# Seven block products for eight in the down projections and in the long convolution's input projection

### What is the reference?

```python
def _ffn_sub(x, shift, scale, gate, g, w1, w3, w2):
    h = _rmsnorm(x, g) * (1 + scale) + shift
    return x + gate * ((jax.nn.silu(h @ w1) * (h @ w3)) @ w2)

def _hyena_mixer(h, lp):
    z = _short_conv(h @ lp['w_in'] + lp['b_in'], lp['conv_w'], lp['conv_b'])
    ...
```

### Which lines change?

In `stage_ffn` the separate down stage is gone. A new function `ffn_down` adds its instructions to the same block, behind the up part on every engine, with the seven products there too. Outputs, inputs (22 tiles, 11 to a half) and tokens are halved; a block product is made for the four output tiles of a half, one job each, and the product is the outer loop: all four jobs of `M1`, then all of `M2`, and so on. The weights come in 32 pieces of 11 x 128 x 128 (704 KB) through ten slots; each slot is named by hand, and SP's waits say when it is free. DVE makes the weight sums in the slots and the activation sums in `act_t`; ACT copies `M1`, `M5` and `M7` into `k.X`; the residual comes back in 12 pieces of 576 tokens through POOL's queue and three slots.

`stage_hyena_in` has a block of its own, with the up part's scheme on 12 pairs of output tiles. SP now stores `k.X` and the finished tiles, ACT adds the bias and makes the middle tap, DVE the outer taps. Both parts are written out without loops of the hardware.

```diff
+def ffn_down(k, A, layer, scratch, tag, act_t, prod, added, mul, n):
+    KH = FT // 2
+    PIECE = KH * 128
+    at = [WB, RK0, H0, H0 + PIECE, ..., H0 + 5 * PIECE, WB + PIECE, RK0 + PIECE]
+    b11, b12, b21, b22 = (act_t[:, KH * a:KH * a + KH, TH * b:TH * b + TH] for a in range(2) for b in range(2))
+    ORDER = ("M1", "M2", "M5", "M7", "M6", "M3", "M4")
+    right = {"M1": b11, "M2": b21, "M5": b11, "M7": b12, "M6": b11, "M3": b22, "M4": b21}
+    left = {"M1": (0, 1, 2, 3), "M2": (4, 5, 6, 7), "M5": (8, 0, 1, 2), "M7": (5, 7, 9, 0), "M6": (4, 6, 3, 8),
+            "M3": (1, 2, 5, 7), "M4": (9, 0, 4, 6)}
+    a22_at = (9, 3, 9, 3)
...
+    acc = lambda m, j: both(k.psum[:, 1024 * ((job(m, j) + 2) % 4):1024 * ((job(m, j) + 2) % 4) + 1024])[:, :, 0:TS]
+    c = lambda a, b, j: k.X[:, 4 * a + j, TH * b:TH * b + TH]
...
+    def sync(sp):
+        for j in range(4):
+            if j == 0:
+                sp.wait_ge(prod, up_done(0, "M4"))
+            elif j == 2:
+                sp.wait_ge(prod, up_done(1, "M7"))
+            fetch(0, 0, j, left["M1"][j])
+        for j in range(4):
+            if j == 1:
+                sp.wait_ge(prod, up_done(1, "M3"))
+            fetch(0, 1, j, left["M2"][j])
+        for j in range(4):
+            if j == 0:
+                sp.wait_ge(prod, up_done(1, "M4"))
+            else:
+                sp.wait_ge(done, done_at("M1", j - 1))
+            fetch(1, 0, j, left["M5"][j])
+            if j == 0:
+                sp.wait_ge(mul, 4 * n)
+            elif j == 1:
+                sp.wait_ge(done, done_at("M1", 3))
+            else:
+                sp.wait_ge(sums, s1_at(j - 2))
+            fetch(1, 1, j, a22_at[j])
...
+    def gpsimd(pool):
+        pool.wait_ge(prod, up_done(1, "M4"))
+        for n_, (a, b, j) in enumerate(xorder):
+            if n_ >= 3:
+                pool.wait_ge(x_used, n_ - 2)
+            pool.dma_start(xpiece[n_ % 3], x_d[:, 4 * a + j, TH * b:TH * b + TH]).then_inc(x_in[n_ % 3], 16)
+
+    def tensor(pe):
+        for m in ORDER:
+            for j in range(4):
...
+                for s in range(2):
+                    for kt in range(KH):
+                        mm = pe.matmul(acc(m, j)[:, s, :], slot[left[m][j]][:, kt, :], right[m][:, kt, s * TS:(s + 1) * TS],
+                                       start=(kt == 0), stop=(kt == KH - 1))
+                mm.then_inc(done, 1)
...
+    def vector(dve):
...
+        def s1(j):
+            dve.wait_ge(slot_in[left["M5"][j]], 16 * nth[M5_ + 2 * j])
+            dve.wait_ge(slot_in[a22_at[j]], 16 * nth[M5_ + 2 * j + 1])
+            tt(slot[left["M5"][j]], slot[left["M5"][j]], slot[a22_at[j]], ALU.add).then_inc(sums, 1)
...
+        for j in range(3):
+            first(j)
+        s1(0)
+        first(3)
+        dve.drain()
+        dve.wait_ge(done, done_at("M1", 3))
+        tt(b11, b12, b11, ALU.subtract).then_inc(turned, 1)
+        dve.wait_ge(done, done_at("M2", 0))
+        finish(0, 0, 0, "M2")
+        s1(1)
+        dve.wait_ge(turned, 1)
+        tt(b12, b22, b12, ALU.subtract).then_inc(turned, 1)
+        for j in range(1, 4):
+            dve.wait_ge(done, done_at("M2", j))
+            finish(0, 0, j, "M2")
+            if j < 3:
+                s1(j + 1)
+        s32(0)
+        s32(1)
+        s32(2)
+        dve.wait_ge(done, done_at("M5", 3))
+        tt(b11, b22, b11, ALU.subtract).then_inc(turned, 1)
+        s32(3)
+        dve.wait_ge(turned, 3)
+        tt(b21, b21, b11, ALU.subtract).then_inc(turned, 1)
+        for j in range(4):
+            dve.wait_ge(done, done_at("M6", j))
+            dve.wait_ge(made, made_at("M7", j))
+            tt(both(c(0, 1, j)), acc("M6", j), both(c(0, 1, j)), ALU.add).then_inc(freed, 1)
+            dve.drain()
+            tt(c(1, 0, j), c(1, 0, j), c(0, 1, j), ALU.add)
+            tt(c(0, 1, j), c(0, 1, j), c(1, 1, j), ALU.add)
+            dve.drain()
+            tt(c(1, 1, j), c(1, 1, j), c(1, 0, j), ALU.add)
+            dve.drain()
+            with_x(1, 1, j, c(1, 1, j))
+            with_x(0, 1, j, c(0, 1, j))
+            with_x(1, 0, j, c(1, 0, j))
+            s4(j)
+        for j in range(4):
+            dve.wait_ge(done, done_at("M3", j))
+            finish(0, 1, j, "M3")
+        for j in range(4):
+            dve.wait_ge(done, done_at("M4", j))
+            finish(1, 0, j, "M4")
...
-    stage_gemm(k, tag + "_down", lambda kt: act_t[:, kt, :], FT, A["ffn_w2"][layer].rearrange("(k p) n -> p k n", p=128),
-               KT, H0, evac_residual(k, layer, 1), x_from=scratch["x_d"], x_tiles=True)
...
 def stage_hyena_in(k, A, scratch, norm):
...
-    stage_gemm(k, "hz", lambda kt: k.H[:, kt, :], KT, A["hy_w_in"][0].rearrange("(k p) n -> p k n", p=128), 24, WB, evac,
-               store=lambda act, m, j: (z_d[ds(m, 1), :, :].rearrange("m p t -> (m p) t"), z[:, j, :]), after=after, norm=norm, x_to=scratch["x_d"])
+            load(0)
+            sp.dma_start(scratch["x_d"], k.at(X0, KT * T)).then_inc(x_gone, 16)
+            load(1)
+            for p in range(2, pairs):
+                sp.wait_ge(prod, prod_at(p - 2, "M4"))
+                load(p)
+                store(p - 2, 0)
+                store(p - 2, 1)
...
+            dve.wait_ge(x_gone, 16)
+            dve.wait_ge(norm.ready, 3)
+            tt(t1, h12, h11, ALU.subtract).then_inc(sums_ready, 1)
+            dve.wait_ge(sums_ready, 1)
+            tt(t2, h22, t1, ALU.subtract).then_inc(sums_ready, 1)
...
+                dve.wait_ge(prod, prod_at(p, "M4"))
+                tt(both(c21), acc(p, "M4"), both(c21), ALU.add).then_inc(added, 1)
+                outer_taps(p, 0)
+            outer_taps(pairs - 1, 1)
```

More of the change, by code:

```diff
@@ L589, in stage_ffn @@
     n = FT // 2
+    down_sync, down_gpsimd, down_tensor, down_scalar, down_vector = ffn_down(k, A, layer, scratch, tag, act_t, prod, added, mul, n)
     with nc.Block() as block:
@@ L601, in _ @@
                     sp.dma_start(slab[w], views[w][:, :, ds(off, 256)]).then_inc(slab_in[w], 16)
+            down_sync(sp)
         @block.gpsimd
@@ L618, in _ @@
                     pool.tensor_tensor(s4, a12, s2, ALU.subtract).then_inc(wsum_ready, 1)
+            down_gpsimd(pool)
         @block.tensor
@@ L654, in _ @@
                     product("M4", a22, t4)
+            down_tensor(pe)
         @block.scalar
@@ L675, in _ @@
                 act.activation(both(k.at(CB0, TH)), acc(1, "M1"), ACT.Copy).then_inc(copied, 1)
+            down_scalar(act)
         @block.vector
@@ L726, in _ @@
                     dve.drain()
-    stage_gemm(k, tag + "_down", lambda kt: act_t[:, kt, :], FT, A["ffn_w2"][layer].rearrange("(k p) n -> p k n", p=128),
-               KT, H0, evac_residual(k, layer, 1), x_from=scratch["x_d"], x_tiles=True)
+            down_vector(dve)
 def stage_out(k, A, Y, rows=None):
@@ L1837, in stage_hyena_in @@
 def stage_hyena_in(k, A, scratch, norm):
-    raw, z = k.tiles(BIG, 2, T), k.tiles(BIG + 2 * T, 2, T)
-    z_d = scratch["z_d"]
[L1842 to L1856, removed]
@@ L1858, in stage_hyena_in @@
-    stage_gemm(k, "hz", lambda kt: k.H[:, kt, :], KT, A["hy_w_in"][0].rearrange("(k p) n -> p k n", p=128), 24, WB, evac,
-               store=lambda act, m, j: (z_d[ds(m, 1), :, :].rearrange("m p t -> (m p) t"), z[:, j, :]), after=after, norm=norm, x_to=scratch["x_d"])
+    nc = k.nc
+    TH, TS = T // 2, T // 4
+    pairs = 12
+    wview = A["hy_w_in"][0].rearrange("(k p) n -> p k n", p=128)
+    raw, z = k.tiles(BIG, 4, T), k.tiles(BIG + 4 * T, 4, T)
+    z_d = scratch["z_d"]
+    slab = [k.tiles(WB + 2048 * j, KT, 256) for j in range(2)]
@@ new lines, in stage_hyena_in, with parts @@
+    wsum = [k.tiles(at, 16, 128) for at in (RK0, X0 + 6912)]
+    hsum = [k.tiles(X0 + 2304 * j, 4, TH) for j in range(3)]
+    h11, h12, h21, h22 = (k.H[:, 4 * a:4 * a + 4, TH * b:TH * (b + 1)] for a in range(2) for b in range(2))
+    t1, t2, t4, t3 = hsum[0], hsum[1], hsum[2], h12
+    ORDER = ("M1", "M2", "M6", "M5", "M7", "M3", "M4")
+    def parts(p):
+        a11, a12, a21, a22 = (slab[p % 2][:, 4 * b:4 * b + 4, 128 * a:128 * a + 128] for a in range(2) for b in range(2))
+        s1, s2, s3, s4 = (wsum[p % 2][:, 4 * j:4 * j + 4, :] for j in range(4))
+        return a11, a12, a21, a22, s1, s2, s3, s4
@@ new lines, in stage_hyena_in @@
+    both = lambda v: v.rearrange("p (s n) -> p s n", s=2)
+    out = lambda p, f, t: raw[:, 2 * (p % 2) + f, t * TH:(t + 1) * TH]
+    job = lambda p, m: 7 * p + ORDER.index(m)
+    acc = lambda p, m: both(k.psum[:, 1024 * (job(p, m) % 4):1024 * (job(p, m) % 4) + 1024])[:, :, 0:TS]
+    prod_at = lambda p, m: job(p, m) + 1
+    added_at = lambda p, m: 6 * p + ORDER.index(m)
+    step_at = lambda p, j: 2 * p + j
+    centre_at = conv_at = lambda p, f: 2 * p + f + 1
+    slab_in = [k.sem(f"hz_slab_in{j}") for j in range(2)]
```

259 lines of the change are left out of this document (added).

### What did one profiled run look like?

One profiled execution on the slowest core, in us unless ns is written; L12 is line 12 of the kernel. 1 busy time (PEld: TensorE's weight loads), 2 busy tenths in 40 slices (PEclk: granted clock), 3 DMA queues, 4 the chain that ended last, 5 costly groups with the idle time before them and its releaser, 6 DMA issues. The chain is left out here.

```text
span 5434.8 us, 72549 instructions
## 1 busy us (share of the span) xinstructions
PE 4713.4 (87%) x30080; PEld 3459.3 (64%) x30080; DVE 2392.4 (44%) x3607; ACT 886.7 (16%) x1532; POOL 307.2 (6%) x306
## 2 busy tenths in 40 slices
PE   5999799925888858899989989969997889998997
PEld 3655388815777745677765555537776457776554
DVE  6664377775677651322220023337776232222002
ACT  2000166632222220200000020002111020000001
POOL 0000100000000000111110000000000011111000
PEclk6999899967999979999999999979998999999998
DMA  4353100010000001211121112230000211111110
GB/s 147 140 195 129 35 5 7 3 65 6 1 0 0 0 3 66 74 39 39 39 71 32 32 59 74 73 109 9 35 35 27 109 66 39 39 39 66 40 37 35
DMA packets 220363, 274.04 MB, mean 50 GB/s; under 512 B 17474, under 2 KB 175531, under 8 KB 219086
## 3 DMA queue, kind: packets, MB, share of 16 engines
q1 hardware_dynamic: 206542, 208.45, 12.0%
q10 hardware_dynamic: 13408, 54.41, 2.5%
q0 software_dynamic: 288, 9.44, 0.4%
HBM read 217.62 MB, written 51.51 MB: 50 GB/s over the span
## 5 line engine op out<-in xcount | busy, mean ns | idle before, releaser
L443 PE MATMUL acc<-arena 128*128 128x384 f32 x5088 | 1665.4, 490 | 118.8 <-DMA arena<-in_ffn_w 41.7
L443 PEld LDWEIGHTS acc<-arena 128*128 128x128 f32 x5088 | 973.8, 192 | 798.0 <-issue 137.9
L640 PE MATMUL acc<-arena 128*128 128x288 f32 x4928 | 1208.2, 409 | 35.1 <-ACT arena L336 23.6
L640 PEld LDWEIGHTS acc<-arena 128*128 128x128 f32 x4928 | 943.1, 192 | 300.6 <-issue 35.9
L545 DVE SCALAR_TENSOR_TENSOR arena<-acc,arena 128x128 f32<-128x128 f32 (+3 forms) x96 | 47.5, 515 | 820.0 <-PE acc L443 820.0
L2117 PE MATMUL acc<-arena 128*128 128x256 f32 x1280 | 280.9, 380 | 5.3 <-DVE arena L2289 3.7
L2117 PEld LDWEIGHTS acc<-arena 128*128 128x128 f32 x1280 | 241.9, 190 | 40.6 <-DVE arena L2289 6.5
L1466 PE MATMUL acc<-arena 64*64 64x128 f32 (+1 forms) x3456 | 189.0, 249 | 71.5 <-DVE arena L1668 40.8
L272 DVE SCALAR_TENSOR_TENSOR arena<-arena 128x512 f32<-128x512 f32 x336 | 237.5, 748 | 13.7 <-issue 0.5
L323 ACT ACTIVATE arena<-arena 128x1152 f32<-128x1152 f32 x40 | 46.0, 1161 | 1199.7 <-PEq L400 725.5
L1076 DVE TENSOR_REDUCE arena<-acc 128x1 f32<-128x1280 f32 (+1 forms) x144 | 195.5, 1358 | 104.8 <-PE acc L1002 97.5
(11 more groups left out here) (307 smaller groups left out, 5283.0 us busy)
## 6 DMA issues: line engine op xcount, KB each, us to landing
arena<-in_ffn_w SPq DMA_DIRECT2D x44, 1024.0 KB, 5.3
arena<-in_ada_w SPq DMA_DIRECT2D x20, 2048.0 KB, 10.3
arena<-in_ffn_w SPq DMA_DIRECT2D x16, 1408.0 KB, 7.1
scratch_z_d<-arena ACTq DMA_DIRECT2D x24, 576.0 KB, 2.8
arena<-scratch_z_d SPq DMA_DIRECT2D x12, 1152.0 KB, 6.4
arena<-in_hy_w_in SPq DMA_DIRECT2D x24, 512.0 KB, 3.7
arena<-in_ab_w_in SPq DMA_DIRECT2D x22, 512.0 KB, 4.2
scratch_x_d<-arena POOLq DMA_DIRECT2D x2, 4608.0 KB, 17.5
```

Of the source, the lines that this page charges most:

```text
L443: last = pe.matmul(k.bank(tc, TC), slab[j][:, kt, :], src(kt)[:, tc * TC:(tc + 1) * TC], start=(kt == 0), stop=(kt == n_k - 1))
L640: last = pe.matmul(acc(w, m)[:, s, :], left[:, kt, :], right[:, kt, s * TS:(s + 1) * TS], start=(kt == 0), stop=(kt == 3))
```

### How fast was the old version?

| | |
|---|---|
| median of three runs | 5444.53 us |
| the profiled execution | 5436.63 us, span 5434.8 us |
| mean granted PE clock in it | 0.929 of full speed |
| PE busy | 4713.4 us, 30080 matmul records |
| DVE busy | 2392.4 us |
| L443 (`stage_gemm`), matmul | 5088 records, 1665.4 us |
| L640 (up part), matmul | 4928 records, 1208.2 us |

### Did it help?

The kernel now needs 3.0% less time.

The changed kernel takes 5277.02 us in the median of four runs (5273.86 to 5278.57), the kernel before 5443.51 us in four (5435.15 to 5449.91): a ratio of 0.9695, with a 95% interval from 0.968 to 0.971. The profiled execution of after took 5277.46 us (span 5275.7 us), 159.2 us less than that of before.

A forecast was written before the change was run, and what follows sets the result against it. PE alone was taken to set the pace within stages, with idle hand-over gaps: 64.2 + 64.5 - 1.2 + 34.5 - 2.4 = 159.6 us gained, 5277 us profiled, median near 5285 us; range 5266 to 5315.

The forecast's parts named there:

- Price of a record: Matmul records of 288 columns, priced from the up part: 0.2425 us each, so 1232 take 298.8 us per down part.
- the gap: Idle PE between up and down parts, 20.8 us plus 1.6 us at lower clock; about 22 us gained per layer.
- The convolution: Long-convolution input: 338.7 us instead of 373.2, including 12.8 us for the entry; gain 34.5 us.
- Tails: Work after the last matmul grows: 0.6 us lost per down part, 2.4 us at the convolution input.
- X pieces: Down part's twelve 288 KB loads through POOL's queue: no wait assumed, bounds 0 and 6.4 us per layer.
- rival 2: Down parts: X loads get through only between DVE's work and starve, 6.4 us per layer, 5298 us; chance 0.05.
- Code: PE's code becomes a straight line; its cost was taken as 0.
- rival 4: PE stops for new straight-line code in the three parts, 10 ns each, 76 us gone, 5361 us; chance 0.03.
- The size: Whole kernel: summed gain 159.6 us, 5277 us from the profiled execution, median after near 5285 us.
- Pieces 3 and 4: Down part's weight loads, asked for about 4 us before the last up matmul's end and needed at 21.3 us.
- rival 3: Down weight pieces come slowly: PE waits above 9.3 us each, kernel slower from 11.8, 5877 us at 18.6; chance 0.05.

The follow-up runs named there:

- the doubled product: The changed kernel with one of the seven products made twice in both down projections: 5371.39 us (0.9863).
- The four traffic kernels: Changed kernel plus same-size DRAM copies ahead of each down weight piece: one 5278.57 us, two 5299.40, three 5405.04, three for the first 24 pieces only 5413.52.
- the kernel with three copies: The changed kernel with three extra 704 KB DRAM copies ahead of every down weight piece, four times the weight traffic: 5405.04 us (0.9923).
- the entry experiment: The changed kernel with POOL's second weight sums waiting for DVE's four activation sums at the three seven-product entries: 5277.86 us (0.9681).

### Why was the prediction right?

- *Price of a record, 0.2425 us.* 0.2426 by the doubled product. The down parts took 298.8 us each, as worked out; the gap went whole.
- *The convolution.* First to last matmul 338.4 us against 338.7; taking over the up part's entry with its 12.8 us was right, and PE's wait for DVE's second sum was the same 4.6 us.
- *Tails.* Of the down parts 0.5 us each against 0.6. Of the convolution, last matmul's add to the next stage's first issue, 3491.00 to 3501.18: 10.2 us for 8.6, a loss of 1.6 us where 2.4 was said.
- *X pieces.* They are sixteen a layer, not twelve, as the account of the change and the prediction have it (four more for the first sums); they land in 3.3 us in the median, and PE waits for none: rival 2 falls. Of the trap that the Trainium skill has for loads from POOL's queue (SBUF — State Buffer, SBUF: two separate sides) nothing shows beside these DVE operations. The estimate by the Trainium skill (DMA: Bandwidth & Descriptors, Anatomy of one DMA — SWDGE (gpsimd) path) was 2.7 us.
- *Code.* No idle time in 2464 records (rival 4). The 10 ns in that rival's price were assumed; no row gives them.
- *The size.* 159.1 us of span against 159.6 summed. That they agree to 0.5 us is partly luck: the three stretches that were to change gained 161.2 us, 1.6 more than forecast, and the part of the program ahead of them lost 2.2. The forecast of 5285 us added 7.9 us because the profiled execution of before (5436.63 us) was faster than the median of its runs; that of after lay at its median (5277.46 for 5277.02), so these 7.9 us are the whole miss. Which stage the other runs of before lost them in isn't known: only one execution of it was traced.
- *What was wrong without harm.* A piece was taken as 4.5 us from issue to landing and took 6.4; they are issued in groups, which is the likely reason. Pieces 3 and 4 were asked for 7.7 us ahead of the last up matmul's end (at 2815.85 us), not 4. And the bounds of rival 3 were too wide: it said that PE waits from 9.3 us per piece and the kernel gets slower from 11.8 us, as if the 32 pieces were needed evenly. The four traffic kernels put the start of the waits between 5.1 us per piece (none) and 7.7 (9.8 us of waits), near the 7.8 us worked out for the 24 pieces up to M7's last job. With the 7 waits per layer of the kernel with three copies, each followed by a job 2 us longer, the kernel would be slower than before from about (187 + 80 - 14)/24 = 10.5 us; that is an estimate. The forecast stood because a transfer of a piece's size costs 2.55 us of the queue.

The DMA issues of after, layer 0 (KB each, median us to landing), show both loads:

```profile
arena<-in_ffn_w SPq DMA_DIRECT2D x32, 704.0 KB, 6.4
arena<-scratch_x_d POOLq DMA_DIRECT2D x16, 288.0 KB, 3.3
```

### What carries over to other kernels?

Where one engine is busy without a gap, count its instructions by a pitch measured in a stage that already runs the new shape; entry and tail are taken over from that stage too; here the sum held to 2 us. For a stream of loads ask how many must have landed by each job, not how many there are over the whole stage: the densest prefix sets the limit. A gap between stages has two prices, that of the boundary and that of what is loaded in it; here they were about equal.

### What did the runs show of the hardware?

**A stage that nobody touched moves the whole kernel by up to 20 us.** In the thirteen traced executions the first matmul of the attention stage starts between 648.1 and 652.1 us and its last between 1097.9 and 1118.5 us, and the instructions up to it are the same. Busy times of one stretch of it, in after and then in the kernel of the entry experiment:

```profile
700.00:750.00 50.00, 50.00 (x382) 41.37 (x379) 37.30 (x39) 31.84 (x54) 2.44 (x4) 1.00 0.03 6
```

```profile
700.00:750.00 50.00, 50.00 (x300) 41.15 (x298) 28.95 (x30) 24.36 (x41) 2.43 (x4) 0.76 0.03 6
```

PE is busy for all 50 us in both, but at a mean granted clock of 1.00 in one and 0.76 in the other, with 382 records and 300. In the 50 us before it PE was busy for 41.4 and 40.6 us, at 0.60 and 0.57. Why the clock rises sooner in one isn't settled. Spreads like the 21 us among the four runs of the entry experiment fit this; it was seen only in executions that were traced.

**Two engines on one memory.** DVE's sums of two SBUF tiles take 3.40 and 3.50 us beside POOL's weight sums and 2.56 us without (the rows of the entry experiment). The Trainium skill says (SBUF — State Buffer, SBUF: two separate sides) that for such a pair the port is a lock, held for a whole instruction. The rows agree: POOL's sum that starts at 2224.48 takes 3.58 us where the one before it took 1.27, and ends at 2228.06, 1.1 us after the first DVE sum; the second DVE sum then needs 2.4 us.
